# Paired weight loads at the start and in the first feed-forward of a decoder layer

### Which function is being tuned?

```python
def modulate(h, shift, scale):
    return h * (1 + scale) + shift

def swiglu(h, w_gu, w_down):
    g, u = jnp.split(h @ w_gu, 2, axis=-1)
    return (jax.nn.silu(g) * u) @ w_down

# D_MODEL 2048, D_FF 5632, SEQ 8192
mod = (jax.nn.silu(c) @ w_ada[l] + b_ada[l]).reshape(B, 9, 1, D)

h = modulate(rms_norm(x, g_ffn1[l]), mod[:, 0], mod[:, 1])
x = x + 0.5 * mod[:, 2] * swiglu(h, w_ffn1_gu[l], w_ffn1_down[l])
...   # token mixer (pooling and windowed attention), then the second feed-forward
```

### Which lines change?

x comes in four transfers of four chunks each. The shift and scale tile of a chunk, and u and g of a feed-forward step from step 1 on, lie side by side in DRAM and are loaded by one DMA of 128 x 4096 into two neighbouring slots (0/1, 2/3 or 4/5); both slots must be free, and both tiles count as landed together. Single tiles (step 0, down tiles, the other modulation tiles) take slot 11 if it is free, else the highest free slot among 0 to 6. The sum of squares moves from after chunk 7 to after chunk 5, and the chunks of step 0 are spread from chunk 6 on.

```diff
+def pair_of(tag):
+    if tag[0] == "ada" and tag[1] < 2:
+        return ("ada", 0, tag[2]), ("ada", 1, tag[2])
+    if tag[0] == "f1" and tag[1] in ("g", "u") and tag[2]:
+        return ("f1", "u", tag[2]), ("f1", "g", tag[2])
+    return None
...
+    both = [s for s in range(0, NBASE - 1, 2)]
...
-            if usable:
+            if pair_of(tag):
+                if tag == pair_of(tag)[0]:
+                    pairs = [s for s in free if s in both and s + 1 in free]
+                    if not pairs:
+                        return
+                    s = pairs[0]
+                else:
+                    s = slot[pair_of(tag)[0]] + 1
+                free.remove(s)
+            elif usable:
                 s = usable[0]
...
             elif free:
-                s = free.pop(0)
+                s = max(free) if phase_of(tag) == "f1" else free[0]
+                free.remove(s)
             else:
                 return
...
-    ring = [sb(f"ring{i}", (128, SLOT), BF16) for i in range(NBASE)]
+    ring_pair = {s: sb(f"ring{s}", (128, 2 * SLOT), BF16) for s in range(0, NBASE - 1, 2)}
+    ring = [ring_pair[s - s % 2][:, s % 2 * SLOT:s % 2 * SLOT + SLOT] for s in range(NBASE - 1)]
+    ring.append(sb(f"ring{NBASE - 1}", (128, SLOT), BF16))
...
+    def landed(tag):
+        if pair_of(tag):
+            tag = pair_of(tag)[0]
+        return at(f"slot{ring_slot.get(tag, 0)}", tag)
...
-    CHUNKS_AT = {8: (0, 1, 2), 9: (3, 4, 5), 10: (6, 7, 8), 11: (9, 10, 11), 12: (12,), 13: (13,), 14: (14,), 15: (15,)}
-    SUMS_AT = {9: (0,), 10: (2, 4), 11: (6,), 12: (8, 10), 14: (12,)}
+    STAT = 5
+    CHUNKS_AT = {6: (0, 1), 7: (2, 3), 8: (4, 5), 9: (6, 7), 10: (8, 9), 11: (10, 11), 12: (12,), 13: (13,), 14: (14,), 15: (15,)}
+    SUMS_AT = {8: (0,), 9: (2,), 10: (4,), 11: (6,), 12: (8, 10), 14: (12,)}
...
-                if c == 7:
+                if c == STAT:
...
@@ gpsimd, load
                 if ring_before[tag] is not None:
                     e.wait_ge(*at(*K.release[ring_before[tag]]))
-                    e.wait_ge(*at(f"slot{s}", ring_before[tag]))
+                    e.wait_ge(*landed(ring_before[tag]))
+                if pair_of(tag):
+                    if tag == pair_of(tag)[1]:
+                        e.dma_start(out=ring_pair[s - 1], in_=load_of(tag)).then_inc(*up(f"slot{s - 1}", pair_of(tag)[0], 16))
+                    continue
...
@@ sync
-        for c in range(NCH):
-            e.dma_start(out=xT[:, c, :], in_=xT_d[c * 128:(c + 1) * 128, :]).then_inc(*up(f"ldx{c // 4}", c, 16))
+        for i in range(4):
+            e.dma_start(out=xT[:, 4 * i:4 * i + 4, :].rearrange("p a b -> p (a b)"), in_=xT_d[i]).then_inc(*up(f"ldx{i}", i, 16))
```

More of the change, by code:

```diff
@@ L150, in din @@
         return nc.dram_tensor(name, list(shape), F32, kind="ExternalInput").ap()
-    xT_d = din("xT", (D, TT))
+    xT_d = din("xT", (4, 128, 4 * TT))
     par_d = din("par", (128, 227))
@@ L155, in build_program @@
     bias_d = din("bias_tab", (128, 4096))
-    w_ada = din("w_ada", (9 * NCH, 128, SLOT))
-    w_gu = {f: din(f"w_{f}_gu", (2 * NJ, 128, SLOT)) for f in ("f1", "f2")}
+    w_ada0 = din("w_ada0", (NCH, 128, 2 * SLOT))
+    w_ada = din("w_ada", (7 * NCH, 128, SLOT))
+    w_gu = {"f1": din("w_f1_gu", (NJ, 128, 2 * SLOT)), "f2": din("w_f2_gu", (2 * NJ, 128, SLOT))}
     w_dn = {f: din(f"w_{f}_down", (NJ, 128, SLOT)) for f in ("f1", "f2")}
@@ L288, in load_of @@
         kind = tag[0]
+        if kind == "ada" and tag[1] < 2:
+            return w_ada0[tag[2]]
+        if kind == "f1" and tag[1] in ("g", "u"):
+            return w_gu[kind][tag[2]] if tag[2] else w_gu[kind][0][:, (tag[1] == "g") * SLOT:(tag[1] == "g") * SLOT + SLOT]
         if kind == "ada":
-            return w_ada[tag[1] * NCH + (4 * tag[2] + tag[3] if len(tag) > 3 else tag[2])]
+            return w_ada[(tag[1] - 2) * NCH + (4 * tag[2] + tag[3] if len(tag) > 3 else tag[2])]
         if kind in ("f1", "f2"):
@@ L407, in take @@
             s = ring_slot.get(tag, 0)
-            e.wait_ge(*at(f"slot{s}", tag))
+            e.wait_ge(*landed(tag))
             return ring[s]
@@ L1058, in start @@
             for c in range(NCH):
-                e.wait_ge(*at(f"ldx{c // 4}", c // 4 * 4 + 3))
+                e.wait_ge(*at(f"ldx{c // 4}", c // 4))
                 e.activation(out=hT[:, c, :], in_=xT[:, c, :], func=AF.Square).then_inc(*up("sq_a", (0, c)))
@@ L1374, in pair @@
                 K.empties(("adap", c), "modp", c)
-            for c in range(8):
+            for c in range(STAT + 1):
                 pair(c)
             e.wait_ge(*at("rs", (0, 2)))
-            e.wait_ge(*at("modp", 7))
-            for c in range(8, NCH):
+            e.wait_ge(*at("modp", STAT))
+            for c in range(STAT + 1, NCH):
                 pair(c)
-                if c >= 11:
-                    e.wait_ge(*at("modp", c))
                 for ch in CHUNKS_AT[c]:
@@ L1386, in start @@
                         e.wait_ge(*at("h_a", (0, ch - 2)))
-                    if c == 10 and ch == 8:
+                    if ch > STAT:
                         e.wait_ge(*at("modp", ch))
@@ L1426, in f1_sum @@
             if k == 1:
-                e.wait_ge(*at(f"slot{ring_slot.get(('f1', 'u', j), 0)}", ("f1", "u", j)))
+                e.wait_ge(*landed(("f1", "u", j)))
                 if j > 1:
@@ L1431, in f1_sum @@
             elif k == 2:
-                e.wait_ge(*at(f"slot{ring_slot.get(('f1', 'g', j), 0)}", ("f1", "g", j)))
+                e.wait_ge(*landed(("f1", "g", j)))
                 e.wait_ge(*at("ws1", (j, 1)))
@@ L2114, in _host_layout @@
         "bias_tab": np.ascontiguousarray(bias_tab.reshape(128, 4096)),
-        "w_ada": np.concatenate([col_tiles(w_ada[:, 0:2 * D]), quarters(w_ada[:, 2 * D:6 * D]),
+        "w_ada0": np.ascontiguousarray(col_tiles(w_ada[:, 0:2 * D]).reshape(2, NCH, 128, D).transpose(1, 2, 0, 3).reshape(NCH, 128, 2 * D)),
+        "w_ada": np.concatenate([quarters(w_ada[:, 2 * D:6 * D]),
                                  col_tiles(w_ada[:, 6 * D:8 * D]), quarters(w_ada[:, 8 * D:])]),
@@ L2128, in _host_layout @@
         gu = col_tiles(f(inputs[f"w_ffn{i}_gu"])[0]).reshape(2, NJ, 128, SLOT)
-        shared[f"w_f{i}_gu"] = np.ascontiguousarray(gu.transpose(1, 0, 2, 3).reshape(2 * NJ, 128, SLOT))
+        shared[f"w_f{i}_gu"] = (np.ascontiguousarray(gu[::-1].transpose(1, 2, 0, 3).reshape(NJ, 128, 2 * SLOT)) if i == 1 else
+                                np.ascontiguousarray(gu.transpose(1, 0, 2, 3).reshape(2 * NJ, 128, SLOT)))
         down = f(inputs[f"w_ffn{i}_down"])[0]
@@ L2153, in _host_layout @@
         m = dict(shared)
-        m["xT"] = xt
+        m["xT"] = np.ascontiguousarray(xt.reshape(4, 4, 128, TT).transpose(0, 2, 1, 3).reshape(4, 128, 4 * TT))
         m["cpar"] = cpar
```

### Where does the old version spend its time?

One profiled execution on the slowest core, in us unless ns is written; L12 is line 12 of the kernel. 1 busy time (PEld: TensorE's weight loads), 2 busy tenths in 40 slices (PEclk: granted clock), 3 DMA queues, 4 the chain that ended last, 5 costly groups with the idle time before them and its releaser, 6 DMA issues.

```text
span 2594.8 us, 47490 instructions; the slowest of 8 cores (2580.3 to 2594.8 us)
## 1 busy us (share of the span) xinstructions
PE 2437.2 (94%) x15075; PEld 1378.3 (53%) x15075; DVE 1662.2 (64%) x2760; ACT 826.3 (32%) x1527; POOL 653.9 (25%) x798
## 2 busy tenths in 40 slices
PE   0578999999999999999989999999999999999999
PEld 0356677677777777546544444444444444444444
DVE  0355776777777776452766677547585767768586
ACT  1445234344444443375641111126212111121210
POOL 1148455555555552001110000000000000000000
PEclk9879999999999999999989999999999999999999
DMA  9998666676766676349953444542555455445554
GB/s 209 185 145 137 114 111 120 120 122 122 122 123 123 123 123 112 58 91 159 158 99 70 80 83 78 90 82 57 83 89 90 78 95 88 82 82 88 92 90 154
DMA packets 76559, 280.57 MB, mean 108 GB/s; under 512 B 8608, under 2 KB 9248, under 8 KB 76064
## 3 DMA queue, kind: packets, MB, share of 16 engines
q0 software_dynamic: 71136, 257.46, 58.3%
q1 hardware_dynamic: 5184, 20.07, 2.2%
HBM read 526.53 MB, written 8.39 MB: 206 GB/s over the span
## 4 chain that ended last, share of the span: by engine, by line
PE 82%; DMA 6%; issue 3%; DVE 3%; ACT 2%; POOL 2%; another core or an unknown queue 1%; SPq 0%; DVEq 0%; ACTq 0%; POOLq 0%
PE ps L669 19%; PE ps L514 18%; PE ps L939 12%; PE ps L530 10%; PE ps L675 9%; DMA ring<-w_ada 4%; PE ps L797 4%; PE ps L500 4%; PE ps L622 2%; POOL acc L1942 2%; DMA xT_s<-xT 2%; DVE xT_s L1415 1%; ACT hT L1080 1%; PE ps L488 0%
## 5 line engine op out<-in xcount | busy, mean ns | idle before, releaser
L1415 DVE SCALAR_TENSOR_TENSOR xT_s<-ps,der,xT_s 128x512 f32<-128x512 f32 (+2 forms) x984 | 659.5, 682 | 220.1 <-PE ps L530 66.5
L1942 POOL TENSOR_TENSOR acc<-prod,acc 128x512 f32<-128x512 f32 x280 | 369.1, 1318 | 333.8 <-ACT prod L1114 315.3
L530 PE MATMUL ps<-act,ring 128*128 128x384 bf16 x1728 | 329.5, 326 | 0.2
L514 PE MATMUL ps<-hT,ring 128*128 128x288 bf16 x2064 | 288.2, 289 | 9.1 <-ACT f1h L1128 5.7
L514 PEld LDWEIGHTS ps<-hT,ring 128*128 128x128 bf16 x2064 | 203.2, 99 | 75.6 <-issue 12.0
L1114 ACT ACTIVATE prod<-ring,scf 128x512 f32<-128x512 bf16 x300 | 208.3, 714 | 106.1 <-DMA ring<-w_ada 88.7
L669 PE MATMUL ps<-hT,ring 128*128 128x512 bf16 x1008 | 233.7, 379 | 0.2
L1929 POOL DMA_DIRECT2D ring<-w_f_gu x176 | 95.9, 545 | 479.9 <-PE ps L669 266.0
L530 PEld LDWEIGHTS ps<-act,ring 128*128 128x128 bf16 x1728 | 167.6, 98 | 87.8 <-issue 0.9
L514 PE MATMUL ps<-f1t,f1s 128*128 128x288 bf16 x1376 | 186.7, 286 | 0.0
L1605 DVE TENSOR_TENSOR half<-half,ps 128x512 f32<-128x512 f32 x126 | 86.4, 686 | 156.2 <-PE ps L669 156.0
(11 more groups left out here) (203 smaller groups left out, 3328.8 us busy)
## 6 DMA issues: line engine op xcount, KB each, us to landing
ring<-w_f_gu POOLq DMA_DIRECT2D x176, 512.0 KB, 6.6
ring<-w_ada POOLq DMA_DIRECT2D x144, 512.0 KB, 8.6
ring<-w_f_down POOLq DMA_DIRECT2D x88, 512.0 KB, 6.9
xT_s<-xT SPq DMA_DIRECT2D x16, 576.0 KB, 42.4
ring<-w_ga POOLq DMA_DIRECT2D x16, 512.0 KB, 6.2
ring<-w_gb POOLq DMA_DIRECT2D x16, 512.0 KB, 7.1
ring<-w_up POOLq DMA_DIRECT2D x16, 512.0 KB, 6.5
ring<-w_o POOLq DMA_DIRECT2D x16, 512.0 KB, 6.2
```

Of the source, the lines that this page charges most:

```text
L514: o = e.matmul(banks[b][:, 0:288], w[:, kc, :], src[:, kc, 288 * r:288 * r + 288], start=first and kc == 0, stop=kc == 7, skip_group_check ...
L530: o = e.matmul(banks[b][:, 0:384], tile[:, 512 * jj + 128 * (m % 4):512 * jj + 128 * (m % 4) + 128], act[(GD * (t // 4) + jj) % 8][:, b0:b ...
L1415: e.scalar_tensor_tensor(out=xT[:, m, b0:b1], in0=banks[b][:, 0:b1 - b0], scalar=gate_v[gate][:, m:m + 1], in1=xT[:, m, b0:b1], op0=ALU.mu ...
L1942: e.tensor_tensor(out=accb if kc == 15 else acc, in0=prod[kc % 2], in1=acc, op=ALU.add).then_inc(*up("acc", micro))
```

### What were the times without the change?

| what | value |
|---|---|
| time, median of 3 | 2598.88 us |
| the profiled execution's own time | 2596.38 us |
| its span (slowest core) | 2594.8 us, cores 2580.3 to 2594.8 |
| TensorE busy | 2437.2 us, 94% |
| VectorE, ScalarE, GpSimd busy | 1662.2, 826.3, 653.9 us |
| GpSimd's DMA queue | 257.46 MB written, 58.3% of 16 engines' span |
| chain of waits that ended last | PE 82%, DMA 6%, issue 3%, DVE 3% |
| 0 to 100 us: TensorE busy | 16.3 us |
| 400 to 700 us: TensorE busy | 296.25 us |

### Faster or slower?

Change in run time: +10.2%.

The kernel after the change takes 2864.77 us where the one before took 2598.32 us beside it (medians): a ratio of 1.1023, 95% interval 1.1007 to 1.1039. It is 10% slower. The ratio and its interval leave out one execution of the kernel after, of 3130.23 us, in which the four cores of one die had spans of 2990 to 3129 us at a granted clock of 0.85 to 0.87.

What follows compares the result with a forecast made beforehand. DMA engines were taken to bound the start, TensorE the first feed-forward. Stalls of 4.3 to 6.6 us in some 32 steps, about 175 us, less 4 at the start, gave 2770 us, 8 times in 10 between 2700 and 2830.

Steps and rivals of the forecast that it cites:

- The pair of step j+2 is issued only after the last product of step j, 0.2 to 2.5 us into the next step.: First feed-forward, from step 9: the third pair of slots is never wholly free, so the load goes out 0.2 to 2.5 us late.
- A pair lands 9.8 us after issue, one tile's 6.6 and 3.2 for the second.: First feed-forward loads: one tile lands in 6.6 us, a second 512 KB at 164 GB/s adds 3.2, a pair takes 9.8.
- 4.3 to 6.6 us of stall in a step, as VectorE empties the down products' banks too late.: First feed-forward: a bank frees at 11.3 to 13.6 us, TensorE needs one at 7.0; 138 to 211 us over 32 steps.
- That this stall is the whole price of a step.: First feed-forward: the sum charged each step only TensorE's stall of 4.3 to 6.6 us, about 175 us in all.
- Only some 32 steps are hit.: First feed-forward: the stall was charged to some 32 steps, following the plan of slots from step 9 on, 138 to 211 us.
- ScalarE's longer wait lies partly in the shadow of VectorE's.: First feed-forward: ScalarE, which already waited 4.43 us for a modulation tile, waits longer, partly hidden by the stall; no separate size given.
- 0 to 6 us are gained at the start.: Start, bound by full DMA engines: pairing moves the same bytes, so a gain of 0 to 6 us; 4 entered the sum.
- the 20.7 us that the prediction called a step: First feed-forward, bound by TensorE: its steps were taken as 20.7 us long, from 642.00 to 662.72.

### Why the direction was right and the size too small

The forecast was 2770 us, between 2700 and 2830; measured were 2864.77 us, against 2598.32 before. Steps are counted from 1 here, the kernel's own step 0.

The main cause: the up tile u and the gate tile g of a step must find two neighbouring free slots, and in the steady state (steps 9 to 40) the third pair of slots is never free as a whole. So the load for step j+2 waits for the last product of step j and takes both modulation tiles and the down tile with it in one burst. The pair lands 8.6 us after its issue, about 10 us into the step that needs it 4 us in. VectorE waits for it with the additions behind it that empty TensorE's banks, ScalarE waits for the modulation tile behind the pair, and TensorE stands idle for 4.7 us in each step. With u and g single again, and all else of the change kept, the kernel took 2594.36 us, ratio to before 0.9998 (0.9988 to 1.0008); with the neighbouring slots kept and each tile brought by its own transfer it took 2806.49 us. So, against the 2595.13 us of the kernel before beside these two, some 211 us are the rule on slots, and some 58 us the pair's single transfer and joint landing.

Point by point:

- *The pair of step j+2 is issued only after the last product of step j, 0.2 to 2.5 us into the next step.* Right. The trace after has the issue 1.7 us into the step (717.14 against a begin at 715.41), with both modulation tiles and the down tile behind it by 718.74.
- *A pair lands 9.8 us after issue, one tile's 6.6 and 3.2 for the second.* Too high. It landed after 8.6 (median). The second 512 KB was put down at 3.2 us, from the rate of a stretch in which all DMA engines were full; in the steps they were not (share 0.48), and it cost 2.0 to 2.2 us (6.6 or, from 500 to 1000 us, 6.2 us for one tile before; 8.6 or 8.4 for two after).
- *4.3 to 6.6 us of stall in a step, as VectorE empties the down products' banks too late.* As idle time this was right: from 400 to 1000 us TensorE was idle for 99.2 us in 21 steps of 28.5 us, 4.7 us each, against 0.15 us each before, and all of it stands before down products that wait for VectorE (L1448 empties a bank; L1367, a short instruction on the modulation, stands right behind the sum too):

```profile
L565 PE MATMUL ps<-act,ring 128*128 128x384 bf16 x1008 | 220.9, 356 | 99.2 <-DVE mod L1367 55.0 <-DVE xT_s L1448 44.2
```

- *That this stall is the whole price of a step.* This step failed. A step grew by 6.6 us, not 4.6. The other 2.1 us are the same matmuls at a lower clock: TensorE was busy for 23.8 us in a step and 21.7 before, and its granted clock in the stretch fell from 1.00 to 0.91. In one step, after a wait of 4.7 us for a bank, four matmuls took 1.44 us where four had taken 0.81 us before the wait; over the 4 us from 727 to 731 us the granted clock was 0.58, near the lower of its two levels (1.2 of 2.4 GHz). Over 32 steps that is about 67 us that the sum had no term for. The Trainium skill, in "TensorE: Matmul & The Clock Gate", section "HAM oscillation — how this bites in real kernels", tells of a kernel whose TensorE falls back to the lower clock at every wait for a transfer. The trace agrees, though the wait here is for a bank behind a late transfer: 0.58 behind the stall, 0.91 in the stretch with these stalls, and 1.00 with 0.9 us of idle time a step in the kernel in which VectorE's sums stood later and one modulation tile went ahead of the pair.
- *Only some 32 steps are hit.* This step failed too. The plan of slots was followed only from where it repeats, and steps 2 to 8 were left at no cost without a reason. They lost 52.8 us, a fifth of the whole. There up to three modulation tiles a step are used, and they lie in the slots of pairs as well: by the kernel's plan the pairs of steps 4, 5, 7, 8 and 10 go out only after such a tile has been used. Transfers and matmuls then take turns. The kernel after (length, busy time of PE, PEld, DVE, ACT and POOL, granted clock, DMA share, GB/s), where the kernel before wrote 151 and 147 GB/s:

```profile
180.00:190.00 10.00, 0.62 (x5) 0.29 (x3) 2.41 (x5) 1.61 (x4) 1.05 (x2) 0.71 0.93 136
190.00:200.00 10.00, 10.00 (x66) 7.22 (x64) 5.19 (x10) 6.27 (x12) 7.71 (x7) 0.78 0.00 0
```

It is also another wait that holds TensorE there. From 165 to 300 us it waited for ScalarE's copy of a product, which stands behind ScalarE's wait for a modulation tile, and never for the down products' banks, as these products begin only in step 8; before, the same wait came to 6.9 us (us in all, times, longest):

```profile
PE ps L549 <- ACT f1h L1163: 47.2, 4, 13.4
```

- *ScalarE's longer wait lies partly in the shadow of VectorE's.* Half right, and more than a detail. With VectorE's sums made later, which took its wait away, the kernel took 2891.57 us; with one modulation tile issued ahead of the pair, which brought ScalarE's wait down to 4.4 us and VectorE's up by 1.8, it took 2922.72 us; with both edits 2657.02 us. The two waits lie side by side. With the first edit ScalarE's held TensorE for 5.6 us a step, with the second VectorE's for 6.3. The prediction priced only one of them.
- *0 to 6 us are gained at the start.* In the time nothing was. Step 1 ended at 172.9 us and at 173.1 before. In the profiled executions of the five other kernels with this start it ended at 168.2 to 171.2 us, so up to 5 us sooner, but with u and g single again step 40 ended at 1016.4 us, against 1015.8 before. The DMA engines were full either way and wrote 167 and 168 GB/s from 90 to 150 us. In the Trainium skill, "DMA: Bandwidth & Descriptors", section "Rules for kernel authors", maximum bandwidth asks for 128 partitions and at least 1 MiB per DMA; here, transfers of 512 KB written (1 MB read) already moved what those of 1024 KB did, so the larger size brought nothing in this stretch.

The prediction put 5.5 us on each of 32 steps, 175 us in all. That sum lacked about 53 us in the early steps and 67 us of lower clock, and had the stall itself 0.8 us a step too high, some 25 us. The measured loss is 266 us. Also, the 20.7 us that the prediction called a step were the distance between two loads of u; a step took 21.8 us on average. The sum does not use it.

Of what both edits did not bring back (2657.02 against 2595 to 2600 us), about 37 us lie before the end of step 8 (355.1 against 317.7 us) and 0.7 us in each of the 32 steps after. Steps 2 to 8 took 144.6 us before and 197.3 after; 201.1 with the sums later, 192.4 with the tile ahead, 183.9 with both edits, and 194.8 with each tile brought by its own transfer. So most of their loss stays with any of these, and it comes from the slots (145.7 us with u and g single again). How much of it is one wait or the other stays open.

### What carries over to other kernels?

Merging two loads of a ring also merges their releases and asks for a contiguous hole, so count the slots again by hand, in order of issue, from the first step on: a free slot whose neighbour is held is no lookahead for a pair. When an engine waits late for data, list every engine that waits for the same burst before naming a cause, since taking away one of two parallel waits may gain nothing, as it did here. For a stall that comes once a step, look whether the granted clock falls behind it, and add the matmuls' extra time at the lower clock: here 2.1 us to a stall of 4.7.

### What did the runs show of the hardware that was not expected?

At the start two queues share the DMA engines: q1 brings x, q0 the weight tiles. From 20 to 50 us, before (packets, MB written, share of 16 engines):

```profile
q0 software_dynamic: 868, 3.16, 65.5%
q1 hardware_dynamic: 869, 3.55, 37.8%
```

and after:

```profile
q1 hardware_dynamic: 328, 5.29, 52.4%
q0 software_dynamic: 322, 2.35, 48.9%
```

In both kernels the two queues moved nearly the same number of packets, 868 and 869 before, 322 and 328 after. So the bytes went by the size of a packet: from 4.1 to 16.1 KB for x, from 3.6 to 7.3 KB written for the weights. x moved 5.29 MB in place of 3.55, and its last squares started at about 62 instead of 88 us; the weights paid for it with 2.35 in place of 3.16 MB. Counted as read from DRAM, where a weight tile is twice as large, both together moved 9.9 MB before and 10.0 after: what one stream won the other lost. No run changed the size of one stream alone.
